# Natural block order in the stick-breaking attention, and early partial sums of the first output projection

**Profiler page.** One profiled execution on the slowest core, in us unless ns is written; L12 is line 12 of the kernel. 1 busy time (PEld: TensorE's weight loads), 2 busy tenths in 40 slices (PEclk: granted clock), 3 DMA queues, 4 the chain that ended last, 5 costly groups with the idle time before them and its releaser, 6 DMA issues.

```text
span 2263.8 us, 51127 instructions; the slowest of 8 cores (2249.7 to 2263.8 us)
## 1 busy us (share of the span) xinstructions
PE 2169.8 (96%) x18188; PEld 1520.9 (67%) x18188; DVE 639.1 (28%) x1365; ACT 792.0 (35%) x2269; POOL 438.4 (19%) x603
## 2 busy tenths in 40 slices
PE   5799999999999999999799999999999999999998
PEld 4566766667667777778644788886666666655564
DVE  4641111111112444444524300033322212211114
ACT  4425555555554434343612355550000000001111
POOL 1013323223232111110110011142332322310000
PEclk9899999999999999999989999999999999999999
DMA  9843444435445564647984443436644545427454
GB/s 231 219 79 56 89 76 86 77 51 93 75 80 89 86 118 72 116 79 128 151 192 168 113 72 66 76 57 99 100 78 65 92 80 91 75 52 138 104 119 158
DMA packets 107390, 228.95 MB, mean 101 GB/s; under 512 B 16784, under 2 KB 42000, under 8 KB 101392
## 3 DMA queue, kind: packets, MB, share of 16 engines
q0 software_dynamic: 63936, 142.63, 40.0%
q1 hardware_dynamic: 40176, 80.66, 11.5%
q10 hardware_dynamic: 3040, 2.39, 0.3%
HBM read 331.48 MB, written 36.77 MB: 163 GB/s over the span
## 4 chain that ended last, share of the span: by engine, by line
PE 90%; DMA 3%; ACT 3%; issue 2%; DVE 1%; ACTq 0%; POOL 0%; DVEq 0%; SPq 0%; POOLq 0%
PE bank L1844 21%; PE bank L782 15%; PE bank L769 13%; PE bank L1780 10%; PE bank L2084 10%; PE bank L1553 5%; PE bank L1033 1%; DMA arena<-xall 1%; PE bank L1114 1%; PE bank L1153 1%; PE bank L1121 1%; PE bank L1304 1%; PE bank L1224 1%; PE bank L1119 1%; DMA o_sv<-arena 1%
## 5 line engine op out<-in xcount | busy, mean ns | idle before, releaser
L1844 PE MATMUL bank<-arena 128*128 128x368 bf16 (+1 forms) x3072 | 477.6, 317 | 0.0
L782 PE MATMUL bank<-arena 128*128 128x256 bf16 (+1 forms) x3584 | 420.6, 275 | 20.1 <-ACT arena L883 8.2
L1844 PEld LDWEIGHTS bank<-arena 128*128 128x128 bf16 x3072 | 297.9, 98 | 169.3
L782 PEld LDWEIGHTS bank<-arena 128*128 128x128 bf16 x3584 | 348.5, 98 | 78.0 <-issue 23.4
L769 PE MATMUL bank<-arena 128*128 128x368 bf16 (+3 forms) x1792 | 307.5, 326 | 1.5 <-DVE arena L838 1.5
L769 PEld LDWEIGHTS bank<-arena 128*128 128x128 bf16 x1792 | 163.8, 98 | 121.3 <-issue 3.1
L1780 PE MATMUL bank<-arena 128*128 128x256 bf16 x2048 | 227.8, 274 | 0.0
L2084 PE MATMUL bank<-arena 128*128 128x448 bf16 (+2 forms) x1280 | 222.5, 337 | 0.0
L1780 PEld LDWEIGHTS bank<-arena 128*128 128x128 bf16 x2048 | 200.3, 98 | 25.5 <-issue 0.4
L460 POOL DMA_DIRECT2D arena<-w_in x192 | 104.9, 563 | 545.2 <-PE bank L1777 296.5
L1890 ACT ACTIVATE arena<-bank 128x368 bf16<-128x368 f32 (+1 forms) x96 | 38.5, 473 | 439.9 <-PE bank L1844 439.9
(11 more groups left out here) (195 smaller groups left out, 2159.6 us busy)
## 6 DMA issues: line engine op xcount, KB each, us to landing
arena<-w_in POOLq DMA_DIRECT2D x320, 256.0 KB, 8.7
arena<-xall SPq DMA_DIRECT2D x24, 1024.0 KB, 9.9
arena<-w_out POOLq DMA_DIRECT2D x12, 896.0 KB, 16.4
arena<-csk POOLq DMA_DIRECT2D x16, 512.0 KB, 5.8
arena<-csv POOLq DMA_DIRECT2D x16, 512.0 KB, 5.5
arena<-cfk POOLq DMA_DIRECT2D x16, 512.0 KB, 7.1
arena<-cfv POOLq DMA_DIRECT2D x16, 512.0 KB, 9.4
arena<-w_out POOLq DMA_DIRECT2D x8, 1024.0 KB, 16.0
```

The source lines that it names most:

```text
L782: ins = pe.matmul(out=bk[0:rows, 0:264 if n == 1 else 256], lhsT=hT[:, c, t0:t0 + rows], rhs=w[:, c, :], start=(c == 0), stop=(c == 15))
L1844: ins = pe.matmul(out=o, lhsT=slab[:, k, wc], rhs=h1T[:, k, t0:t1], start=(k == 0), stop=(k == 15))
```

**Timings so far.**

| what | value |
| --- | --- |
| time, median of 3 runs | 2263.07 us |
| the profiled execution's own time | 2265.41 us |
| span of its slowest core (the eight: 2249.7 to 2263.8) | 2263.8 us |
| TensorE (PE) busy | 2169.8 us, 96% |
| weight loads (PEld) busy | 1520.9 us, 67% |
| ScalarE (ACT) busy | 792.0 us, 35% |
| VectorE (DVE) busy | 639.1 us, 28% |
| GpSimd (POOL) busy | 438.4 us, 19% |
| chain that ended last | PE 90%, DMA 3%, ACT 3%, issue 2% |
| mean granted clock of TensorE, core 7 | 0.988 |

**Task.**

```python
def sb_core(q, k, v, qpos, kpos):
    z = jnp.einsum('bqhd,bkhd->bhqk', q, k).astype(jnp.float32) * ATTN_SCALE
    before = kpos[None, :] < qpos[:, None]
    log_stay = jnp.where(before, jax.nn.log_sigmoid(-z), 0.0)
    after = lax.cumsum(log_stay, axis=3, reverse=True) - log_stay
    a = jnp.where(before, jnp.exp(jax.nn.log_sigmoid(z) + after), 0.0)
    return jnp.einsum('bhqk,bkhd->bqhd', a.astype(v.dtype), v)
...
mix = jnp.concatenate([fo * jax.nn.silu(fz), so * jax.nn.silu(sz)], axis=-1)
hp = hp + jnp.einsum('bsn,nd->bsd', mix, w_out0)
```

**Patch.** Each core now owns every second block (0, 2, 4, ... or 1, 3, 5, ...). In the stick-breaking groups the keys and values are stored in natural order: each tile that leaves PSUM is written to both places of its pair, once with weight 1 and once with weight 0, by a per-core input. z = 0 is then the later block of the pair on all cores, so the earlier block alone needs the partner. GpSimd's two additions of a step are made in another order: first the later block's softplus plus the running sum (`Sodd`), which this step's suffix sum reads, then the earlier block's on top. Six quarters of the first output projection (token blocks 0 to 2, columns 0 to 1023) sum 14 of their 16 heads in group 7's steps from step 12 on, at most three heads at a place in the order; their last two heads follow after the group. Their residual rows are loaded in group 7, and the order of the quarters after it changes, with the second half of the weights first read in the third quarter. A number of semaphores are merged.

```diff
-OWN = {0: [0, 3, 4, 7, 8, 11, 12, 15], 1: [1, 2, 5, 6, 9, 10, 13, 14]}
+OWN = {h: list(range(h, 16, 2)) for h in (0, 1)}
...
+EARLY = [(i_, q_) for i_ in range(3) for q_ in (0, 1)]
+EARLY_HEADS = [hd_ for hd_ in range(16) if hd_ not in (6, 7)]
...
+            if g_ == 7 and s_ >= 12 and not todo_:
+                early_part(ev_)
...
+        def by_slots(eng, other, dst, src, prior):
+            for s in range(2):
+                w = slot_weight(other, s)
+                if prior:
+                    ins = eng.scalar_tensor_tensor(out=dst(s), in0=src, scalar=w, in1=dst(s), op0=ALU.mult, op1=ALU.add)
+                else:
+                    ins = eng.tensor_scalar(out=dst(s), in0=src, scalar1=w, scalar2=None, op0=ALU.mult)
+            return ins
...
+        def pe_early(pe, T, k):
+            kind, g, i, q = TILE[T]
+            if k == 0:
+                wait_bank(pe, T)
+                pe.wait_ge(s_ea, ACT_EV[TURN_TILE[6, 1, 0]])
+            for hd in EARLY_HEADS[3 * k:3 * k + 3]:
+                if (i, q) == EARLY[0]:
+                    pe.wait_ge(s_wo[0][hd // 4], 16)
+                ins = pe.matmul(out=banks[T % 3][:, :], lhsT=mixT[:, hd, i * 128:(i + 1) * 128], rhs=wo(hd, q),
+                                start=(hd == 0), stop=(hd == 15))
+            if hd == 15:
+                ins.then_inc(s_pt, 1)
...
         def pool_sum_sb(pool, g, s):
...
-            pool.tensor_tensor(out=new[:, lo:512], in0=spb[n % 2][0][:, lo:512], in1=spb[n % 2][1][:, lo:512], op=ALU.add
-                               ).then_inc(s_S1, 1)
-            lo1 = step_lo(base, pp + 1)
-            pool.wait_ge(s_S1, SUM1_NO[g, s])
-            pool.tensor_tensor(out=new[:, lo1:512], in0=new[:, lo1:512], in1=Srun[k % 2][:, lo1:512], op=ALU.add
-                               ).then_inc(s_S, 1)
+            if k:
+                pool.wait_ge(s_sp, 2 * n + 1)
+                pool.wait_ge(s_S, SUM_NO[divmod(PRIOR[g, s], NSTEP)])
+                pool.tensor_tensor(out=Sodd[:, lo1:512], in0=hi[:, lo1:512], in1=Srun[k % 2][:, lo1:512], op=ALU.add
+                                   ).then_inc(s_So, 1)
+            if pp == 0:
+                return
+            pool.wait_ge(s_sp, 2 * n + 2)
+            if lo < lo1:
+                ins = pool.tensor_tensor(out=new[:, lo:lo1], in0=hi[:, lo:lo1], in1=low[:, lo:lo1], op=ALU.add)
+            if k:
+                pool.wait_ge(s_So, ODD_NO[g, s])
+                ins = pool.tensor_tensor(out=new[:, lo1:512], in0=low[:, lo1:512], in1=Sodd[:, lo1:512], op=ALU.add)
+            ins.then_inc(s_S, 1)
...
         def pe_suffix_sb(pe, g, s):
...
             for z in range(2):
-                pe.matmul(out=o[z][:, lo:512], lhsT=minus_SLI, rhs=sp_[z][:, lo:512], start=False, stop=False, skip_group_check=True)
+                ins = pe.matmul(out=o[z][:, lo:512], lhsT=minus_SLI, rhs=sp_[z][:, lo:512], start=False,
+                                stop=(z == 0 and pp == first), skip_group_check=True)
...
+            if lo < lo1:
+                ins = pe.matmul(out=o[1][:, lo:lo1], lhsT=minus_ones, rhs=sp_[0][:, lo:lo1], start=False, stop=(pp == first),
+                                skip_group_check=True)
...
             if pp < first:
                 pe.wait_ge(s_S, SUM_NO[divmod(PRIOR[g, s], NSTEP)])
-                for z in range(2):
-                    pe.matmul(out=o[z][:, lo1:512], lhsT=minus_ones, rhs=Srun[(first - pp) % 2][:, lo1:512], start=False, stop=False, skip_group_check=True)
-            for z in range(2):
-                pe.matmul(out=o[z][:, lo:512], lhsT=minus_other_first(pp) if z else minus_own_first(pp), rhs=sp_[1 - z][:, lo:512],
-                          start=False, stop=True, skip_group_check=True).then_inc(s_c, 1)
+                pe.matmul(out=o[0][:, lo1:512], lhsT=minus_ones, rhs=Srun[(first - pp) % 2][:, lo1:512], start=False, stop=True,
+                          skip_group_check=True).then_inc(s_c, 1)
+                pe.wait_ge(s_So, ODD_NO[g, s])
+                pe.matmul(out=o[1][:, lo1:512], lhsT=minus_ones, rhs=Sodd[:, lo1:512], start=False, stop=True,
+                          skip_group_check=True).then_inc(s_c, 1)
...
-        OUT0_SEQ = [(i, q) for i in range(4) for q in (0, 1)] + [(i, q) for i in range(4) for q in (2, 3)]
+        OUT0_SEQ = [(3, 0), (3, 1)] + [(i, q) for i in range(3) for q in (2, 0, 3, 1)] + [(3, 2), (3, 3)]
...
-        HP_BUF = (0, 1, 2, 3, 0, 1, 0, 1, 0)
+        HP_BUF = (4, 5, 2, 3, 0, 1, 0, 1, 0)
...
         def pool_out0(pool):
-            for k in range(3):
+            load_v1(pool, 2)
+            for k in range(2):
+                pool.wait_ge(s_xn1, k + 1)
+                pool.wait_ge(s_hs[4 + k], 16)
                 load_v1(pool, k)
```

More of the change, by code:

```diff
@@ L149, with early_part, close_early @@
 turns_ = []
+EARLY = [(i_, q_) for i_ in range(3) for q_ in (0, 1)]
+EARLY_HEADS = [hd_ for hd_ in range(16) if hd_ not in (6, 7)]
+open_ = []
+def early_part(ev):
+    if not open_:
+        if not early_:
+            return
+        open_.append((new_tile("P", 7, *early_.pop(0)), 0))
+    tile, k = open_.pop()
+    if 3 * k + 3 < len(EARLY_HEADS):
+        ev.append(("P", (tile[1], k)))
+        open_.append((tile, k + 1))
+    else:
+        ev.append(tile)
+def close_early(ev):
+    while open_:
+        early_part(ev)
+early_ = list(EARLY)
 def add_values(ev, g, s):
@@ L243 @@
 SUM_NO = {}
-SUM1_NO = {}
+ODD_NO = {}
 PRIOR = {}
@@ L252 @@
             pn_ += 1
-sum_, sum1_, last_ = 0, 0, None
+sum_, odd_, last_ = 0, 0, None
 for g_ in range(NSB):
@@ L290 @@
 FOX_HALVES = [(g_, hh_, base_) for g_ in range(NSB, 8) for hh_ in range(2) for base_ in (512, 0)]
+VALUE_TILE = {(g_, i_): T_ for T_, (k_, g_, a_, i_) in enumerate(TILE) if k_ == "V"}
+KEY_TURN = {(g_, i_): T_ for T_, (k_, g_, a_, i_) in enumerate(TILE) if k_ == "X"}
+OTHER_KEYS = {(g_, a_, i_ - 2): T_ for T_, (k_, g_, a_, i_) in enumerate(TILE) if k_ == "K"}
 KEY_TILE = {(g_, i_): T_ for T_, (k_, g_, a_, i_) in enumerate(TILE) if k_ == "O"}
@@ L367, in take, with slot_weight @@
                 return view_at(off, shape, dt)
+        def slot_weight(other, s, rows=128):
+            return gT[0:rows, 48 + (s ^ other):49 + (s ^ other)]
+        def by_slots(eng, other, dst, src, prior):
[3 more added lines that the diff above has]
+                    ins = eng.scalar_tensor_tensor(out=dst(s), in0=src, scalar=w, in1=dst(s), op0=ALU.mult, op1=ALU.add)
+                else:
+                    ins = eng.tensor_scalar(out=dst(s), in0=src, scalar1=w, scalar2=None, op0=ALU.mult)
+            return ins
         def bank_bf(i):
@@ L379, in build_program @@
         minus_ones = cst_h[:, H_ONES, :]
[L381 to L390, removed]
+        not_other_first = cst_b[:, B_NOD, :]
+        gT = main.take([128, 50], F32)
         lngbT = main.take([128, 64], F32)
@@ L427, in build_program @@
         Srun = [rC.take([128, 512], F16) for _ in range(2)]
+        Sodd = rC.take([128, 512], F16)
         rsum = view_at(sums_off, [128, 4], F32)
+        rowf = view_at(sums_off + 256, [128, 32], F32)
+        rowg = view_at(sums_off + 512, [128, 32], F32)
         mixq = view_at(sums_off + 2048, [128, 4, 128], BF16)
@@ L556, in sp_norm0 @@
                 sp.dma_start(out=cst_f[:, 1:NCST, :], in_=cst[:, 128:].rearrange("p (a b) -> p a b", a=NCST - 1)).then_inc(s_cst2, 16)
-                sp.dma_start(out=lngbT, in_=lngb).then_inc(s_lnw, 16)
+                sp.dma_start(out=lngbT, in_=lngb).then_inc(s_clf, 16)
                 for b in range(4):
@@ L692, in pe_forget @@
             for other in range(2):
[L693 to L697, removed]
+                ins = pe.matmul(out=o[:, 64 * other:64 * other + 64], lhsT=E_f[1 - other],
+                                rhs=logf[:, 8 * (1 - other):8 * (1 - other) + 8, :], start=False, stop=(other == 1))
             ins.then_inc(s_F, 1)
@@ L753, in pe_tile @@
                 ins.then_inc(s_pt, 1)
+                return
+            if kind == "P":
+                pe_early(pe, T, (len(EARLY_HEADS) - 1) // 3)
                 return
@@ L792, in dve_tile @@
             dve.wait_ge(s_pt, T + 1)
-            if kind == "K":
+            if kind == "K" and GROUPS[g][0]:
+                x = KEY_TURN[g, i - 2]
+                if x < T:
+                    dve.wait_ge(s_ed, DVE_EV[x])
+                kt = KT[g % 2][:, hh, 1024 * (i - 2):1024 * (i - 1)].rearrange("p (j s n) -> p j s n", s=2, n=128)
+                by_slots(dve, 1, lambda s: kt[:, :, s, :], bk.rearrange("p (j n) -> p j n", j=4), x < T).then_inc(s_ed, 1)
+            elif kind == "K":
                 dve.tensor_copy(out=KT[g % 2][:, hh, i * 512:i * 512 + 512], in_=bk[:, :]).then_inc(s_ed, 1)
@@ L807, in dve_tile @@
                     return
+                if GROUPS[g][0] and i < 16:
+                    if i >= 8:
+                        dve.wait_ge(s_ed, DVE_EV[VALUE_TILE[g, i - 8]])
```

(77 more changed lines are left out.)

120 lines of the change are left out of this document (62 added, 58 removed).

**Predicted.** The prediction took TensorE to bound the kernel in the stick-breaking groups. From 2263 us it took 25 for columns, added 3 for the opening and took 12 for the early quarters: 2229 us, with 2216 to 2245 holding 8 times in 10.

**After the run.** New time over old: 0.9854, so faster.

The changed kernel takes 2231.86 us (median of 4 runs) against 2263.53 us before on the same chip. The ratio is 0.9854, with a 95% interval of 0.984 to 0.9867: faster by 1.3 to 1.6%. The forecast was 2229 us with 2216 to 2245.

The account below looks back on a forecast made before the run.

Parts of the forecast that it names:

- columns taken out come off the end: Stick-breaking groups: TensorE busy 157.3 of 160 us, so matmul columns removed shorten the kernel nearly one for one, 0.417 ns each.
- The net 27.3 us of columns: Stick-breaking groups: 73,728 partner-pass columns go, 8,192 come back in small pieces; 65,536 fewer, 27.3 us, taken as 25.
- the effect that the prediction named and put at half its size: Short stick-breaking steps: ScalarE already ends some waits, which grow a little, so 25 us gain instead of 27.3.
- GpSimd's addition: Stick-breaking steps: up to 1.15 us before the last suffix matmul, expected hidden; if exposed, about 2314 us (slower: chance 0.04).
- The two numbers beside it: Stick-breaking: a step of about 7 us, and GpSimd's additions at 0.43 to 1.15 us coming to about 85 us.
- VectorE's second write of each tile: Stick-breaking groups: each key and value tile evicted twice, 0.42 us more per value tile, hidden as VectorE is busy 28 of 160.
- The 3 us charged for it in the opening: Opening stretch: VectorE also normalises there, so the double evictions are not hidden and add 3 us.
- early quarters fill idle time and win back clock: Group 7 and projection start: 17.9 us of work moved into 17.5 us idle and 9.5 us clock loss; gain 12 us.
- the residual rows would burden busy DMA engines: Group 7 and projection start: DMA engines 90 to 98% busy get 3 MB more, one reason for counting only 12 us.
- the two large terms: The gains of 25 us in the stick-breaking groups and 12 us around group 7 and the projection's start.

**Why the prediction was right.**

The main cause of the gain is the pass taken out of the stick-breaking suffix sum. With both partner passes put back alone, through a matrix of zeros, the stick-breaking stage went from 548.3 to 575.0 us and no other stage moved by more than 0.3 us: the passes are worth 26.7 us, of which the rest of the change takes back 3.6 in that stage (it was 571.4 us before). The second cause is the part of the first output projection done early, in the last forgetting group: 10.8 us. The forecast, 2229 us, lies 3 us from the measured 2231.86. Its terms:

- That TensorE bounds the stick-breaking groups, so that columns taken out come off the end, at 0.417 ns each: right, and shown by that run. The net 27.3 us of columns were put at 25 us after waits; the stage fell by 23.1 us. The missing 2 us are waits, mostly for ScalarE in the short diagonal steps, the effect that the prediction named and put at half its size. With the passes in, TensorE waits there for 9.9 us by the profile, without them for 11.7, and more stands in gaps too short for that column. With the 64 small matmuls of the diagonal steps left out as well (3.4 us by columns), the stage was 1.9 and 2.7 us shorter on the two cores whose clock stayed full: in those steps a column was worth about two thirds of its price, an estimate from these two. On the other six cores the granted clock fell to half for 3.4 us, which takes back 1.7 us each time and leaves 1.1 us at the median.
- That GpSimd's addition, now between softplus and the suffix matmul of the same step, stays hidden: right. One wait of 0.2 us in the stage. The two numbers beside it were off and didn't matter: a step of 512 queries took 6.0 us before and 5.6 after (medians of core 3), not about 7, and the 80 additions sum to 69 us, not to 85. The timeline of one full step after the change shows why they are hidden (core 3, start, duration, engine, line):

```profile
182.97 1.15 ACT L1152 ACTIVATE arena<-arena 128x512 f16<-128x512 f32 x2
183.82 1.15 POOL L1171 TENSOR_TENSOR arena<-arena 128x512 f16<-128x512 f16 x1 [5.56 <-ACT arena L1152]
...
186.60 0.38 PE L1213 MATMUL bank<-arena 128*128 128x512 f16 x1
...
186.82 0.38 PE L1216 MATMUL bank<-arena 128*128 128x512 f16 x1
```

`Sodd` is ready at 184.97 us and read at 186.82: 1.85 us to spare. The two matmuls of 512 columns also show the pace of the stream, 0.22 us from start to start. The Trainium skill, page "TensorE: Matmul & The Clock Gate", section "Back-to-back issue gap", gives N / 2.4 + 2.5 ns for an isolated matmul on a warm array, 216 ns at 512 columns, and about 131 ns for a stream of weight loads and matmuls. In this stream, with a weight load for each matmul, the trace shows the 0.22 us of the first and not the second. By that formula the 128 matmuls fewer would be worth another 0.3 us, an estimate too small for any run here to show.

- That VectorE's second write of each tile is hidden in the stage: right. With one write for each tile the stage took 548.3 us, as with two, while VectorE's busy time fell by 39 us. The 3 us charged for it in the opening was the mis-sized term: the opening grew by 0.5 us, and one write brought back 0.4 us, less than the 3 us by which kernels with the same instructions in the opening differ.
- That the early quarters fill idle time and win back clock at the end of group 7, 12 us: right in mechanism, a little high. The forgetting stage and the projection together fell by 10.8 us; beside a kernel without the early quarters (2243.81 us) they save 9.3 us there, from 18 us of moved work, while another 3 us of that kernel's time stand in its opening, unexplained. At the end of the group idle time fell from 16.1 to 11.5 us and the granted clock rose from 0.84 to 0.92. TensorE worked for 14.3 us at half clock instead of 22.8, so idle time gave 4.6 us and the clock 4.2. The Trainium skill, the same page, section "What's actually happening", says that "the default state is throttled, and activity releases the throttle"; the trace agrees in this stretch, where the level rose with the work put into the gaps.
- That the residual rows would burden busy DMA engines: right for the engines. With the six quarters computed whole after the group again and their residual rows still loaded in it, the kernel took 2249.68 us; on core 3 the cached values landed after 13.0 us instead of 7.1 and TensorE waited 4.8 us for them. In the changed kernel itself they land after 10.0 us and TensorE waits for none.

The errors cancel in part, which is luck: 1.9 us and 1.2 us too much gain in the two large terms, 2.5 us too much cost in the opening, 0.6 us together. The rest of the 3 us is that the metric is the slowest core, whose time fell by 31.7 us where the cores' median span fell by 33.4, and that the kernel before took 2263.5 us beside the changed one and not 2263.

**What to carry to other kernels.**

Where one engine is busy 98% of a stage, the price of work taken out is its columns; then look for steps in which that engine already waits, since there a column is worth less (about two thirds, in the diagonal steps here), and less still where the gaps it leaves let the clock fall (1.7 us each time here). An order that depends on the core can be paid for on an idle engine (39 us more of VectorE, none of it seen) to save passes on the bounding one. Filling the gaps of a latency-bound stretch wins back clock as well as idle time, but watch what else the DMA engines carry in that stretch: with the same loads and no work moved in, TensorE waited for cached values.

**What the runs showed of the hardware.**

- A scalar read from memory makes VectorE's eviction slower: `tensor_scalar` from PSUM on 128x256 takes 480 ns with the weight in SBUF and 425 ns with a constant, on 128x512 746 and 691 ns (core 3, after and with one write); some 55 ns for each instruction in either size.
- The length of a stage is far steadier than the time of the kernel: with the same instructions the stick-breaking stage's median came out at 548.1 to 549.0 us in three kernels, while the opening, with DMA engines 81% busy on core 3, came out between 143.6 and 146.8 us.
- A short idle stretch inside a stage that is otherwise full can cost clock: TensorE had been busy for 2.4 of 4.0 us when its granted clock fell from 1.00 to 0.51, 1.2 GHz, for 3.4 us in which it was busy throughout, and the cores of one kernel stood 1.7 us apart for each such fall (the stick-breaking stage without the 64 small matmuls: 545.5 and 546.3 us with none, 547.0 to 547.3 with one, 548.8 with two).
- 3 MB added to a stretch with DMA engines at 95% moved the landing of another queue's 512 KB loads from 7.1 to 13.0 us on core 3 (7.1 to 9.7 and 12.0 to 14.8 over the cores).
